# Starting the first input units before the shift is known, in a third order of the early work

## The edit

The input loads come in another order: x in two halves, the scale's weights for output columns 0 to 511, units 0 and 1, the scale's other columns, units 2 and 3, and then the shift's eight tiles. Since h1 @ w = (normed x * scale) @ w + shift @ w, four early units (q0, k0, v0, q1) are multiplied with `mixh` and `mixl`, the parts of normed x times scale, first over k tiles 0 to 3, then over 4 to 7. The shift's share of them is added afterwards: `shift_rows` multiplies the shift (two columns, high part and remainder) with the weights of two units at a time, `shift_columns` turns the resulting rows into a bias. The fifth unit (k1) is the first on the whole `h1`. q1 and k1 leave the attention of head 0, and v1 and u0 are now the only units between the steps of heads 0 and 1. VectorE reads the scale's sum after one normed tile, works on four shift tiles ahead of the last four low parts, and TensorE sums the shift ahead of the last unit's last low products. The squares of x go to their own tiles, so that they don't wait for TensorE.

Elsewhere, the joints wait for the high parts alone, make two of the three products, and then wait for the low part; ScalarE splits two tiles before the other rms at one joint; and the first unit of the output projection is begun ahead of the last head's values.

```diff
-FIRST_COND = (0, 1, 2, 3, 4, 5, 8, 6, 9, 7, 10, 11, 12, 13, 14, 15)
-DIRECT = (8, 9)
-BETWEEN = [("q1", "k1"), ("v1", "u0"), ("q2", "k2"), ("v2", "u1"), ("q3", "k3"), ("v3",), ("u2",), ("u3",)]
+EARLY = 4
+BETWEEN = [("v1",), ("u0",), ("q2", "k2"), ("v2", "u1"), ("q3", "k3"), ("v3",), ("u2",), ("u3",)]
...
+    def load_scale(e, i):
+        at = RING * e + i
+        j = at % RING
+        if at >= RING:
+            sp.wait_ge(cond_used, at - RING + 1)
+        src = wcond[KT + 2 * i:KT + 2 * i + 2, :, 512 * e:512 * e + 512].rearrange("a p n -> p a n")
+        sp.dma_start(cond[:, j, :].rearrange("p (a n) -> p a n", a=2), src).then_inc(cond_in[j], 16)
...
-    sp.dma_start(x[:, :, :], xin[:, :, :]).then_inc(s_x, 16)
-    for at in range(2 * KT):
-        load_cond(FIRST_COND[at], at % RING)
     def load_in(u):
         kind, p = QKVU[u]
         load_unit(u, u % RING, w8_at(4 * int(p) + "qkvu".index(kind)))
-    for u in range(RING):
-        load_in(u)
+    sp.dma_start(x[:, 0:4, :], xin[:, 0:4, :]).then_inc(s_x[0], 16)
+    sp.dma_start(x[:, 4:KT, :], xin[:, 4:KT, :]).then_inc(s_x[1], 16)
+    for i in range(4):
+        load_scale(0, i)
+    load_in(0)
+    load_in(1)
+    for i in range(4):
+        load_scale(1, i)
+    load_in(2)
+    load_in(3)
+    for n in range(KT):
+        load_cond(KT + n, n)
...
+    def sumsq(ks):
+        for k in ks:
+            pe.wait_ge(sq_ready, k + 1)
+            mm = pe.matmul(AX[:, 0, :], con_("ones"), mix1[:, k, :], start=k == 0, stop=k == KT - 1)
+        mm.then_inc(sq_used, 1)
...
+    def mod_part(m, ks, used):
+        pe.wait_ge(cond_used, used)
+        for k in ks:
             mm = pe.matmul(PR[:, 3, KT * m + k:KT * m + k + 1], macc[:, m, k * P:(k + 1) * P], con_("ones", 0, 1),
                            start=False, stop=True, skip_group_check=True)
         mm.then_inc(msum_done, 1)
+    def early(u, part, other, k, start=False, stop=False):
+        return pe.matmul(in_bank(u), part[:, u, k * P:(k + 1) * P], other[:, k, :], start=start, stop=stop)
+    def early_first():
+        for u in range(2):
+            pe.wait_ge(hi_ready, u + 1)
+            for k in range(4):
+                pe.wait_ge(*xa_high(k))
+                early(u, whi, mixh, k, start=k == 0)
+        pe.wait_ge(lo_ready, 1)
+        for k in range(4):
+            early(0, wlo, mixh, k)
+        for k in range(4):
+            pe.wait_ge(xa_low, k + 1)
+            for u in range(2):
+                early(u, whi, mixl, k)
+        pe.wait_ge(lo_ready, 2)
+        for k in range(4):
+            early(1, wlo, mixh, k)
+    def early_second():
+        for us in ((0, 1), (2, 3)):
+            for k in range(4, KT):
+                pe.wait_ge(*xa_high(k))
+                for u in us:
+                    early(u, whi, mixh, k)
+        for u in range(EARLY):
+            for k in range(4, KT):
+                early(u, wlo, mixh, k)
+        for u in range(EARLY):
+            if u == EARLY - 1:
+                mod_part(0, range(KT), 16)
+            for k in range(4, KT):
+                pe.wait_ge(xa_low, k + 1)
+                early(u, whi, mixl, k, stop=k == KT - 1)
+    def early_unit(u, ks, between=None):
+        pe.wait_ge(hi_ready, u + 1)
+        for k in ks:
+            early(u, whi, mixh, k, start=k == 0)
+            early(u, whi, mixl, k)
+        if between is not None:
+            between()
+        pe.wait_ge(lo_ready, u + 1)
+        for k in ks:
+            early(u, wlo, mixh, k, stop=k == KT - 1)
+    def shift_rows(u):
+        pe.wait_ge(shift_ready, 2)
         for k in range(KT):
...
+            if u == 2 and k == 4:
+                shift_columns(0)
+            for part in (whi, wlo):
+                mm = pe.matmul(AX[0:2, 3 - u // 2 * 2, 0:2 * P], shifts[:, k, :], part[:, u:u + 2, k * P:(k + 1) * P],
+                               start=k == 0 and part is whi, stop=k == KT - 1 and part is wlo,
+                               skip_group_check=True)
+        mm.then_inc(unit_used, 2)
+    def shift_columns(u):
+        pe.wait_ge(rows_taken, u // 2 + 1)
+        for n in (u, u + 1):
+            mm = pe.matmul(AX[:, u // 2 * 3, n:n + 1], pooled[0:2, n * P:(n + 1) * P], con_("ones", 0, 1, rows=2), start=True,
+                           stop=True, skip_group_check=True)
+        mm.then_inc(bias_done, 1)
     pe.wait_ge(s_vec, 16)
     pe.wait_ge(s_con, 16)
     pe.matmul(PR[:, 3, 0:16], con_("ident"), vec[:, V["b_cond"]:V["b_cond"] + 16], start=True, stop=True)
-    pe.wait_ge(cvec_ready, 1)
-    sumsq(0)
-    mod_direct(8)
-    mod_direct(9)
-    mod_first(0)
-    mod_first(1)
+    sumsq(range(KT))
+    mod_part(1, range(4), 4)
+    early_first()
+    early_unit(2, range(4))
+    early_unit(3, range(4), between=lambda: mod_part(1, range(4, KT), 8))
+    early_second()
+    shift_rows(0)
+    shift_rows(2)
...
+    def first_whole(u):
+        pe.wait_ge(hi_ready, u + 1)
+        for k in range(KT):
+            if k == 4:
+                shift_columns(2)
+            pe.wait_ge(h1_ready, k + 1)
+            pe.matmul(in_bank(u), whi[:, u % RING, k * P:(k + 1) * P], h1h[:, k, :], start=k == 0, stop=False)
+        pe.wait_ge(lo_ready, u + 1)
+        for k in range(KT):
+            pe.matmul(in_bank(u), wlo[:, u % RING, k * P:(k + 1) * P], h1h[:, k, :], start=False, stop=False)
+        for k in range(KT):
+            pe.wait_ge(hl_ready, k + 1)
+            mm = pe.matmul(in_bank(u), whi[:, u % RING, k * P:(k + 1) * P], h1l[:, k, :], start=False,
+                           stop=k == KT - 1)
+        mm.then_inc(unit_used, 1)
...
+        if h == HEADS - 1:
+            out_high(OUT_K[:2])
...
             for k in range(KT):
+                pe.wait_ge(hh_ready, KT + KT * (2 + e) + k + 1)
+                pe.matmul(AX[:, 1, c], wdt2[:, 64 * k:64 * k + P], h3h[:, k, c], start=k == 0, stop=False)
+                for j in range(3):
+                    if e == 0 and k == 0:
+                        pe.wait_ge(lo_ready, U_SC + j + 1)
+                    with_high(j, h3h, k, c)
                 pe.wait_ge(*h_low(2 + e, k))
-                for n, hx in enumerate((h3h, h3l)):
-                    mm = pe.matmul(AX[:, 1, c], wdt2[:, 64 * k:64 * k + P], hx[:, k, c], start=k == 0 and n == 0,
-                                   stop=k == KT - 1 and n == 1)
+                mm = pe.matmul(AX[:, 1, c], wdt2[:, 64 * k:64 * k + P], h3l[:, k, c], start=False, stop=k == KT - 1)
                 if e == 1 and k == KT - 1:
                     mm.then_inc(dt_done, 1)
                 for j in range(3):
-                    if e == 0 and k == 0:
-                        pe.wait_ge(lo_ready, U_SC + j + 1)
-                    mm = strip(j, h3h, h3l, 0, k, PR[:, j, :], c, k == 0, k == KT - 1)
+                    mm = with_low(j, h3l, k, c)
                     if e == 1 and k == KT - 1:
                         mm.then_inc(unit_used, 1)
             if e == 0:
...
+    def xa(k):
+        act.wait_ge(ht_ready, k + 1)
+        act.activation(mixh[:, k, :], xn[:, k, :], ACT.Copy, scale=amix[:, k:k + 1]).then_inc(xa_scalar, 1)
+    def xa_whole(k):
+        act.wait_ge(xa_low, k + 1)
+        act.activation(xn[:, k, :], xn[:, k, :], ACT.Copy, scale=amix[:, k:k + 1]).then_inc(xa_full, 1)
...
+    act.wait_ge(s_x[0], 16)
+    squares(range(4))
+    act.wait_ge(s_x[1], 16)
+    squares(range(4, KT))
+    rms(1, sq_used, 1, dst=AX[:, 1, :])
     hi(0, 4, 0)
+    act.wait_ge(mod_ready, 1)
+    xa(0)
     hi(0, 4, 1)
+    xa(2)
+    xa_whole(0)
+    xa_whole(1)
+    hi(0, 4, 2)
+    xa_whole(2)
+    xa_whole(3)
+    hi(0, 4, 3)
     act.wait_ge(mod_ready, 2)
-    for k in range(KT // 2, KT):
+    for k in range(4, KT):
+        xa(k)
+    for k in range(4, KT):
+        xa_whole(k)
+    act.wait_ge(mod_ready, 3)
+    act.activation(shifts[:, :, 0], mod[:, 0:KT], ACT.Copy).then_inc(shift_ready, 1)
+    for k in range(6):
         h1_high(k)
-    for k in range(4):
-        full(k)
-    hi(0, 4, 2)
-    for k in range(4, KT):
-        full(k)
+    hi(0, 4, 4)
+    act.wait_ge(bias_ready, 2)
+    act.activation(kh[:, 0, :], PR[:, 1, :], ACT.Identity, bias=bias[:, 1:2]).then_inc(qkvu_ready, 1)
+    h1_high(6)
+    h1_high(7)
...
+    def mod_scale(e, i):
+        at, c = RING * e + i, slice(512 * e, 512 * e + 512)
+        j = at % RING
+        dve.wait_ge(cond_in[j], 16 * (at // RING + 1))
+        if i > 0:
+            dve.wait_ge(cond_used, at)
+        for a in range(2):
+            part, k = cond[:, j, 512 * a:512 * a + 512], 2 * i + a
+            if k == 0:
+                dve.tensor_scalar(macc[:, 1, c], part, cvec[:, k:k + 1], None, ALU.mult).then_inc(scale_step, 1)
+                continue
+            if a == 1:
+                dve.wait_ge(scale_step, at + 1)
+            ins = dve.scalar_tensor_tensor(macc[:, 1, c], part, cvec[:, k:k + 1], macc[:, 1, c], ALU.mult, ALU.add)
+            ins.then_inc(cond_used if a == 1 else scale_step, 1)
+    def scale(e):
```

(197 more changed lines are left out.)

81 lines of the change are left out of this document (37 added, 44 removed).

## What the kernel has to compute

```
mod = silu(c) @ w_cond + b_cond          # six vectors of 1024: shift_m, scale_m, gate_m, shift_f, scale_f, gate_f
h = rmsnorm(x, g_mix_pre) * (1 + scale_m) + shift_m
q, k, v, u = split(h @ w_in)             # 1024 -> 4 x 512: 16 output tiles ("units") of 128 rows
attn = stick_breaking_attention(q, k, v) # 8 heads
pool = pooling_mixer(u)
x = x + gate_m * rmsnorm(concat(attn, pool) @ w_out, g_mix_post)
h = rmsnorm(x, g_ffn_pre) * (1 + scale_f) + shift_f
x = x + gate_f * rmsnorm(swiglu(h), g_ffn_post)
# second block: h @ w_in_2 (convs, chunked scan, gates), w_o_2, a second swiglu, a final norm
```

## Where the time went without the edit

| | before |
|---|---|
| time, median of three | 1729.86 us (1729.25 to 1730.1) |
| profiled execution | 1728.74 us, span 1726.9 us |
| TensorE busy | 1689.9 us, 98% of the span |
| VectorE, ScalarE, GpSimd busy | 43%, 41%, 46% |
| DMA from 12 to 30 us, from 30 to 40 us | 327 GB/s, 334 GB/s |
| TensorE granted clock, 30 to 50 us | 0.50 |
| TensorE granted clock, 50 to 55, 55 to 60 us | 0.88, 1.00 |
| scores of head 0 begin | 65.01 us |

### Profiler output for the unedited kernel

One profiled execution on the slowest core, in us unless ns is written; L12 is line 12 of the kernel. 1 busy time (PEld: TensorE's weight loads), 2 busy tenths in 40 slices (PEclk: granted clock), 3 DMA queues, 4 the chain that ended last, 5 costly groups with the idle time before them and its releaser, 6 DMA issues.

```text
span 1726.9 us, 22044 instructions
## 1 busy us (share of the span) xinstructions
PE 1689.9 (98%) x8046; PEld 1375.3 (80%) x8046; DVE 736.3 (43%) x1120; ACT 708.9 (41%) x952; POOL 786.3 (46%) x612
## 2 busy tenths in 40 slices
PE   4999999999999999999999999999999999999998
PEld 3777798888888889888888888887888788888887
DVE  4576835111110036567778778676114222222002
ACT  2665545222233345434534545445223444333232
POOL 0533244444447653533443443445444444444763
PEclk8999999999999999999999999999999999999999
DMA  8544322332223323432323232322333232332332
GB/s 314 189 154 149 132 83 72 102 97 95 87 74 93 93 84 126 125 110 93 110 86 110 96 100 98 98 86 89 104 104 126 89 95 87 97 97 72 93 91 74
DMA packets 54132, 184.61 MB, mean 107 GB/s; under 512 B 5904, under 2 KB 8208, under 8 KB 53680
## 3 DMA queue, kind: packets, MB, share of 16 engines
q1 hardware_dynamic: 54064, 183.67, 33.3%
HBM read 179.39 MB, written 4.26 MB: 106 GB/s over the span
## 4 chain that ended last, share of the span: by engine, by line
PE 93%; DVE 3%; DMA 1%; ACT 1%; issue 1%; SPq 0%; DVEq 0%; ACTq 0%
PE PR L549 26%; PE PR L553 26%; PE PR L550 26%; PE PR L563 2%; PE PR L564 2%; PE PR L565 2%; PE AX L947 1%; DMA cond<-wcond 1%; DVE macc L1612 1%; PE AX L681 1%; PE AX L951 1%; PE AX L576 1%; PE AX L707 1%; PE AX L936 1%; PE AX L691 1%
## 5 line engine op out<-in xcount | busy, mean ns | idle before, releaser
L489 POOL TENSOR_TENSOR wlo<-raw,whi 128x512 fp32r<-128x512 f32 (+1 forms) x600 | 780.1, 1325 | 888.8 <-ACT whi L1075 888.7
L1075 ACT ACTIVATE whi<-raw 128x1024 fp32r<-128x1024 f32 x288 | 301.9, 1052 | 153.4 <-PE PR L553 132.3
L549 PE MATMUL PR<-h3h,whi 128*128 128x512 f32 x608 | 245.5, 404 | 0.0
L550 PE MATMUL PR<-h3l,whi 128*128 128x512 f32 x608 | 240.4, 395 | 0.0
L553 PE MATMUL PR<-h3h,wlo 128*128 128x512 f32 x608 | 154.1, 395 | 0.0
L549 PE MATMUL PR<-h4h,whi 128*128 128x512 f32 x351 | 139.4, 397 | 0.0
L550 PE MATMUL PR<-h4l,whi 128*128 128x512 f32 x351 | 138.6, 395 | 0.0
L553 PEld LDWEIGHTS PR<-h3h,wlo 128*128 128x128 f32 x608 | 114.2, 188 | 27.7
L549 PEld LDWEIGHTS PR<-h3h,whi 128*128 128x128 f32 x608 | 114.3, 188 | 26.6 <-issue 1.2
L550 PEld LDWEIGHTS PR<-h3l,whi 128*128 128x128 f32 x608 | 114.4, 188 | 26.4 <-issue 1.0
L549 PE MATMUL PR<-h2h,whi 128*128 128x512 f32 x320 | 126.7, 396 | 0.0
(11 more groups left out here) (328 smaller groups left out, 2979.7 us busy)
## 6 DMA issues: line engine op xcount, KB each, us to landing
raw<-w SPq DMA_DIRECT2D x224, 512.0 KB, 3.5
cond<-wcond SPq DMA_DIRECT2D x48, 512.0 KB, 4.6
raw<-w SPq DMA_DIRECT2D x32, 384.0 KB, 3.1
raw<-w SPq DMA_DIRECT2D x32, 320.0 KB, 2.9
abc_a<-acum_rows SPq DMA_DIRECT2D x8, 512.0 KB, 4.0
abc_b<-acum_rows SPq DMA_DIRECT2D x8, 512.0 KB, 4.1
x<-xin SPq DMA_DIRECT2D x1, 2048.0 KB, 9.9
x_keep<-x SPq DMA_DIRECT2D x1, 2048.0 KB, 7.3
```

The source lines that it names most:

```text
L489: ins = pool.tensor_tensor(wlo[:, j, a:a + n], raw[:, j, a:a + n], whi[:, j, a:a + n], ALU.subtract)
L549: pe.matmul(bank, whi[:, j, w], oh[:, k0 + k, :], start=first and i == 0, stop=False)
L550: pe.matmul(bank, whi[:, j, w], ol[:, k0 + k, :], start=False, stop=False)
L1075: act.activation(whi[:, j, :], raw[:, j, :], ACT.Copy).then_inc(hi_ready, 1)
```

## Measured

Run time stayed within half a per cent, down by 0.44%.

The changed kernel takes 1722.59 us (median of six, 1721.09 to 1723.5) against 1730.05 us for the kernel before on the same chip: a ratio of 0.9956, interval 0.9946 to 0.9966, or 7.5 us less. The forecast was 1717.0 us, with a range up to 1721.5 us: the direction was right, the gain little more than half of the 13 us forecast.

The account below looks back on a forecast made before the run. TensorE was taken to bound the kernel, except at its start, where it waits. An earlier start gains 13 us, less perhaps 1 us in heads 0 and 1, plus up to 1 us at the joints: 1717.0 us, 80% range 1713.0 to 1721.5.

Parts of the forecast that it names:

- The main cause of the gain: Start of the kernel: needing 2 MB of the scale's weights after x, first early products begin near 21 us, not 45.45.
- the length of VectorE's chain: At the start: last shift step ends near 47 to 48 us, at about 0.7 us for a 512-column operation.
- GpSimd's work beside it: In the early units: GpSimd's low parts are slow enough to hold a few products back; no separate size given.
- The clock: Early products of four units: 4 to 6 us allowed for gaps and a lower clock, beside 22.4 us at full clock.
- Scores of head 0: After five units: begin at 62 or 63 us instead of 76.2 us for the kernel before, 13 us gained.
- Thin heads: Heads 0 and 1: one unit less to cover their ScalarE and VectorE chains gives back perhaps 1 us.
- The shift rows: Between the four early units and unit five: they add about 4 us of TensorE work.
- The joints: Later in the kernel: they return up to 1 us of TensorE's 2.1 us wait.
- The strongest way to the other side: Start and first heads: lower clock persists, shift chain slips several us, heads 0 and 1 stall twice each; 1731 us.

## Afterwards

### Why the prediction was right in its direction and wrong in its size

**The main cause of the gain** is as forecast: the kernel no longer holds its first products until both scale and shift are summed. TensorE's wait of 10.0 us for the last sum is gone, the first product starts at 21.92 us and not 45.45 us, and the start alone keeps most of the gain: with the joints put back as they were the kernel still took 0.9973 of the time before (about 4.7 us less), against 0.9956 and 0.9949 in two measurements with them.

**The step that failed** is the length of VectorE's chain. The prediction counted "about 0.7 us for a 512-column operation" and "the last shift step ends near 47 to 48 us". It ended at 48.51 + 5.44 = 53.95 us. The work by itself was counted rightly: 34 operations at 0.7 us and eight at 1.28 us are 34.0 us. With GpSimd's work beside it cut short the chain, from its first scale step to the last shift step, took 37.7 us, of which 3.7 us were waits and 34.0 us work; in the changed kernel it took 41.0 us. Two terms were put at nothing.

The larger one is GpSimd's work beside it. The prediction asked of it only whether it would hold products of TensorE back, and that cost 0.2 us. GpSimd makes the low weight parts of the four early units from 21.2 to 36.2 us, right beside the scale steps and low parts, and VectorE's operations were slower there: 0.96 + 8.44 us for the second half's eight scale steps, 0.48 + 5.82 us with GpSimd's work cut to 64 of 1024 columns; 4.64 and 2.73 us for four low parts; 1.71 and 0.97 us for the two high parts. That is 5.7 us. The Trainium skill, page "SBUF — State Buffer", section "SBUF: two separate sides", says that VectorE and GpSimd share one pair of ports as an exclusive lock: a GpSimd operation, or a VectorE operation in a two-port mode or, against a GpSimd operation that reads SBUF, with two SBUF inputs, holds the pair for the whole instruction. The trace agrees: the steps with two SBUF inputs went from 0.75 us to between 1.04 and 1.66, the normed tiles, whose second input lies in PSUM, took 0.68 us in both runs. The high parts and the second half's first scale step have one SBUF input and were slower too (0.48 us, and 0.78 to 0.96); in which mode they ran no run shows.

The smaller one is the chain's waits, 1.3 us in the changed kernel: 1.1 us for the rms and 0.2 us for TensorE's sum of the scale.

**What it cost.** With GpSimd's early low parts cut short, the stretch from first early product to the scores of head 0 fell from 47.16 us to 43.89 us, and with seven idle products (whose result nobody reads) ahead of the shift's sum to 43.47 us, against 46.93 us in a second trace of the changed kernel; on one chip the latter took 1718.58 us against 1721.74 us. So the contention costs about 3.3 us of time (3.0 to 3.7 us by which traces are paired). The run without the idle products took 8.5 us less than the kernel before on its chip, only 0.5 to 1.0 us more than the changed kernel gained in its measurements; there the times are too few and too scattered (1718.23 to 1720.69 us) to show it. The 5.7 us that VectorE loses don't come back whole: with them gone VectorE waits 1.6 to 2.0 us for TensorE, which sums the scale only behind its queued products.

**The clock** was allowed 4 to 6 us together with gaps, and is not the main cause of what is missing. Ten idle products in the 2.5 us wait brought the full clock back from 40 to 50 us; TensorE then stood 1.7 us ahead of the shift's sum, which began at 53.94 us, as in the changed kernel (54.00 us), and the kernel took 0.9967 of the time before, no less than the changed kernel's 0.9956. Up to the shift's sum VectorE's chain decides. The allowance itself held: with GpSimd's work cut short the 92 early products ahead of the shift's sum took 26.4 us, and at full clock, by 5.6 us for 24, they are 21.5 us.

**Scores of head 0** were forecast at 62 to 63 us and came at 69.08 us: 6 to 7 us late, as much as the shift's last step was. The comparison with the kernel before was sound: 65.01 us and two more units of 5.6 us make 76.2 us, so 7.1 us were gained there.

**Thin heads**, heads 0 and 1 with one unit less each, were priced at "perhaps 1 us" and gave back 0.9: the gain is 6.2 us at head 2. Another 0.8 us went in head 2, which has as many units between its steps as before and was not counted: the gain is 5.4 us from head 3 on. TensorE waits 0.5 us in head 1 and 0.3 us in head 2 for ScalarE's part of the softplus; the rest lies in shorter gaps around it.

**The shift rows** were counted at 4 us. 32 products of 256 columns ran from 56.82 us and the fifth unit began at 61.13 us: 4.3 us, with four column products among them.

**The joints** were to return "up to 1 us" of the 2.1 us wait at the joint into the second block. That wait shrank to 1.6 us, and yet the gain did not grow there: 6.3 us at the joint before it, 6.3 us at this one's first product, 6.4 us at the end. That the gain grew by 1.0 us between head 7 (5.4 us) and the end, as much as was forecast, is luck: 0.8 us of it came ahead of the earlier joint, whose wait the forecast did not name. With both joints put back the kernel lost 2.4 us in its trace and about 3 to 4 us by the ratios of its times; 1.6 us of the trace's difference are products at the lower clock (granted clock 0.74 from 639 to 644 us), which the kernel before does not have in that place. So the joints' share lies between 1 us and about 4 us of the 7.5, and the rest is the start's.

The strongest way to the other side, slower by stalls and clock, came about in part only: shift chain late by 6 us, heads 0 to 2 1.7 us, and the gain was still 7.5 us.

What stays open: why the granted clock fell behind the shift's sum when the low parts were cut short, with and without a wait ahead of it, and stayed full there in the changed kernel. It was worth 0.7 us. The same happened behind the sum in head 7, with no wait ahead of it, in all seven traces with the new start (3.5 to 4.1 us for eight products that took 2.37 us in the kernel before), and that cost the changed kernel 1.4 us. Moving GpSimd's low parts to another time with all their work kept wasn't tried.

### What to carry to other kernels

When work is pulled forward into a stretch that was idle, price each operation beside what will then run on the neighbouring engine: VectorE's steps cost 0.75 us alone and up to 1.66 us beside GpSimd. If that chain releases two stages, as scale and shift here, each loses its share. And cutting one chain only helps up to the next: 5.7 us taken from VectorE were worth about 3.3 us, since TensorE's queued products then came first. Where the start of a run scatters by more than the effect sought, compare the same stretch of each trace, and say what the times alone would have shown.

### What the runs showed of the hardware

- A VectorE step of 128 x 512 with two SBUF inputs: 0.75 us alone, 1.04 to 1.66 us beside GpSimd's subtractions of 128 x 256 and 128 x 512; an operation with one SBUF input 0.48 us alone and 0.78 to 0.96 beside; a tile read partly from PSUM 0.68 us in either case. GpSimd's own pieces of 128 x 256 took 0.99 us on average there.
- Products whose result nobody reads, put into TensorE's waits, do not hold the clock reliably. The ten gave 1.00 from 40 to 50 us in one run and 0.83 in another; seven in the place of a 1.7 us wait did not keep it from falling to 0.66 from 50 to 55 us. The same wait of 2.1 us at the joint left the granted clock at 1.00 in one trace and was followed by 0.74 in another.
- The granted clock can fall behind a sum over partitions (sixteen products of one column) with no wait ahead of it: 0.66 from 187 to 192 us in the changed kernel, 1.00 in the kernel before behind the same sum.
